# Layer 1: the sorted scores turned inside the projection and the halves merged at once; layer 0: the next batch's queries copied ahead of the last result

## The diff under test

In layer 0 the copies of a batch's queries move into a function `queries`, called for the next batch before the last result of this one is awaited; the queries in `QB` are stored by even and odd batches, so that the place is a multiple of the loop's counter. In layer 1 the transposes of `SORTED` move from after the projection into unit 12, ahead of its seventh of eight k-steps, the reversal matmuls to right after that unit, and they now fill both partition halves, so that one merge over 128 partitions replaces two over 64 and a copy. The load of the pages that reuse the ring slot of `b_in` 4 waits for the last rotation as well.

```diff
--- before.py
+++ after.py
@@ -469,6 +469,8 @@
                     for pr in range(4):
                         for what, cache in (("kb", cache_b_k), ("vb", cache_b_v)):
                             s = place((what, pr))
+                            if item((what, pr))[0] == item(("b_in", 4))[0] + SLOTS:
+                                sp.wait_ge(*at("rotated1", 3))
                             for bb in range(2):
                                 for j in range(NPAGE):
                                     pg = page_id(2 * pr + bb, j)
@@ -1161,7 +1163,22 @@
                                            ident[0:n, 0:n])
                     ins.then_inc(S("token_turn_mm"), 1)
 
-            def unit(n):
+            def sorted_turn():
+                pe.wait_ge(*at("sorted", SEL_SAMPLE // 8))
+                for c in range(2):
+                    ins = pe.transpose(PS[:, 7, 128 * c:128 * c + 128], SORTED[:, 128 * c:128 * c + 128], ident)
+                ins.then_inc(S("sort_mm"), 1)
+
+            def sorted_reverse():
+                pe.wait_ge(*at("sort_evac", 1))
+                for c in range(2):
+                    for half in range(2):
+                        ins = pe.matmul(PS[NS * half:NS * half + NS, 6, 128 * c:128 * c + 128],
+                                        TURNED_SORTED[:, 1 - c, NS * (1 - half):NS * (1 - half) + NS], cst("reversal"),
+                                        start=True, stop=True)
+                ins.then_inc(S("sort_mm"), 1)
+
+            def unit(n, between=lambda: None):
 
                 j, t = B_UNITS[n]
                 t0, rows = TILES[t]
@@ -1184,6 +1201,8 @@
                     pe.wait_ge(*at("qkv_evac1", n - 1))
                 wt = ring[:, s, 0:KD * w].rearrange("p (k n) -> p k n", k=KD)
                 for k in range(KD):
+                    if k == 6:
+                        between()
                     for p0, p1, c0, c1 in pieces(t, w):
                         ins = pe.matmul(PS[p0:p1, B_BANK[n], 0:c1 - c0], XT[:, k, t0:t0 + rows], wt[:, k, c0:c1],
                                         start=(k == 0), stop=(k == KD - 1))
@@ -1316,7 +1335,11 @@
             for m in range(2):
                 query_chunk("pi", m, OFF_QI + m * 128)
             for n in range(10, 14):
-                unit(n)
+                if n == 12:
+                    unit(n, sorted_turn)
+                    sorted_reverse()
+                else:
+                    unit(n)
                 for u in range(2 * (n - 10), 2 * (n - 10) + 2):
                     prompt_index_scores(u)
             unit(14)
@@ -1408,16 +1431,6 @@
             prompt_stages(1, 0)[0]()
             pe.wait_ge(*at("bt_evac_act", 6))
 
-            pe.wait_ge(*at("sorted", SEL_SAMPLE // 8))
-            for c in range(2):
-                ins = pe.transpose(PS[:, 4, 128 * c:128 * c + 128], SORTED[:, 128 * c:128 * c + 128], ident)
-            ins.then_inc(S("sort_mm"), 1)
-            pe.wait_ge(*at("sort_evac", 1))
-            for c in range(2):
-                ins = pe.matmul(PS[0:NS, 5, 128 * c:128 * c + 128], TURNED_SORTED[:, 1 - c, NS:P], cst("reversal"),
-                                start=True, stop=True)
-            ins.then_inc(S("sort_mm"), 1)
-
             for b in range(DB):
                 batch_b(b)
 
@@ -1764,6 +1777,9 @@
             for m in range(2):
                 copy_query_chunk("pi", m)
             for n in range(10, 14):
+                if n == 12:
+                    act.wait_ge(*at("sort_mm", 1))
+                    copy(TURNED_SORTED, PS[:, 7, 0:256].rearrange("p (c r) -> p c r", c=2), "sort_evac")
                 unit(n)
                 for u in range(2 * (n - 10), 2 * (n - 10) + 2):
                     prompt_index_relu(u)
@@ -1782,8 +1798,6 @@
                 copy(KT[:, 0:4, 128 * t:128 * t + 128], PS[:, t, :].rearrange("p (g c) -> p g c", g=4), "bt_evac_act")
             act.wait_ge(*at("pq1_zero", 1))
             prompt_stages(1, 0)[0]()
-            act.wait_ge(*at("sort_mm", 1))
-            copy(TURNED_SORTED, PS[:, 4, 0:256].rearrange("p (c r) -> p c r", c=2), "sort_evac")
             for b in range(DB):
                 _, exponentials, turned = prompt_stages(1, b)
                 copy_keys(b, 0)
@@ -1920,10 +1934,12 @@
             for c in range(2):
                 for hp in range(2):
 
-                    src = PS[64 * c:64 * c + 64, 0, :].rearrange("p (t h b q) -> p t h b q", t=4, h=2, b=DB)[:, :, hp]
-                    dst = QBA[64 * c:64 * c + 64, :, hp::2, hp * 16 + c * 8:hp * 16 + c * 8 + 8]\
-                        .rearrange("p b t q -> p t b q")
-                    ve.tensor_copy(dst, src).then_inc(S("qb0"), 1)
+                    for odd in range(2):
+                        src = PS[64 * c:64 * c + 64, 0, :].rearrange("p (t h b u q) -> p t h b u q", t=4, h=2, u=2, q=DQ)
+                        dst = QBA[64 * c:64 * c + 64, 4 * odd:4 * odd + 4, hp::2, hp * 16 + c * 8:hp * 16 + c * 8 + 8]\
+                            .rearrange("p b t q -> p t b q")
+                        ins = ve.tensor_copy(dst, src[:, :, hp, :, odd])
+                    ins.then_inc(S("qb0"), 1)
             ve.wait_ge(*at("qkv_mm0", 18))
             ve.wait_ge(*at("qb0", 4))
 
@@ -1934,13 +1950,16 @@
                 ve.tensor_copy(KPG[:, j % 2, 4:8, :], PS[:, (2 * j + 1) % 4, :].rearrange("p (k n) -> p k n", k=4))\
                   .then_inc(S("kt_evac_dve"), 1)
 
-            def batch_a(b, par):
+            def queries(b, par, place):
+
+                ve.tensor_copy(QCUR[:, par].rearrange("p h r -> p (h r)"), QB[:, bass.ds(place * 256, 256)])\
+                  .then_inc(S("qcur"), 1)
+                ve.tensor_copy(PSM[0], QKV[:, 0:2, bass.ds(b * 128, 128)]).then_inc(S("qchunk"), 1)
+
+            def batch_a(b, par, i):
                 scores, weights, outputs = prompt_stages(0, b)
                 stages = {1: lambda: scores(0), 2: lambda: (weights(0), scores(1)), 3: lambda: weights(1),
                           4: lambda: outputs(0)}
-                ve.tensor_copy(QCUR[:, par].rearrange("p h r -> p (h r)"), QB[:, bass.ds(b * 256, 256)])\
-                  .then_inc(S("qcur"), 1)
-                ve.tensor_copy(PSM[0], QKV[:, 0:2, bass.ds(b * 128, 128)]).then_inc(S("qchunk"), 1)
                 ve.tensor_copy(QZ[:, 1, :], KTF[:, bass.ds(b * TOK, 256)]).then_inc(S("qchunk"), 1)
                 for j in range(NPAGE):
                     if j >= 2:
@@ -1958,6 +1977,7 @@
                 outputs(1)
                 for j in range(2):
                     copy_page(b + 1, j)
+                queries(b + 1, 1 - par, i + (1 if par else 4))
                 ve.wait_ge(*at("exp_done0", b + 2))
                 link(ve.reciprocal(RC[:, par:par + 1], SUMS[:, par:par + 1]))
                 link(ve.tensor_tensor(RC[:, par:par + 1], RC[:, par:par + 1], SGN, ALU.mult))
@@ -1968,12 +1988,13 @@
             ve.wait_ge(*at("places_zeroed", 128))
             ve.sem_inc(S("kt_evac_dve"), 2)
             ve.sem_inc(S("o0_evac"), 1)
+            queries(0, 0, 0)
             for j in range(2):
                 copy_page(0, j)
             with ve.Fori(0, DB // 2) as i:
                 loop(i, 10 + 12)
-                batch_a(i * 2, 0)
-                batch_a(i * 2 + 1, 1)
+                batch_a(i * 2, 0, i)
+                batch_a(i * 2 + 1, 1, i)
             loop_end(DB // 2)
 
 
@@ -2303,18 +2324,17 @@
             ve.wait_ge(*at("sort_mm", 2))
 
 
-            first, second = SORTED[0:NS, :], PS[0:NS, 5, 0:SEL_SAMPLE]
-            taken, other = PICK[0:NS, 0:SEL_SAMPLE], PICK[0:NS, SEL_SAMPLE:2 * SEL_SAMPLE]
-            for rank, (values, least, ties) in enumerate((
-                    (first, LEAST[0:NS], TIES[0:NS]), (second, small[0:NS, 150:151], small[0:NS, 151:152]))):
-                link(ve.tensor_tensor(taken, first, second, ALU.is_ge if rank == 0 else ALU.is_lt))
-                link(ve.tensor_scalar(other, taken, -1.0, PICKED, ALU.add, ALU.mult))
-                link(ve.tensor_tensor(taken, taken, values, ALU.mult))
-                link(ve.tensor_tensor(other, other, taken, ALU.add))
-                link(ve.tensor_reduce(least, other, AX.X, ALU.min))
-                link(ve.tensor_scalar(other, other, least, None, ALU.is_equal))
-                link(ve.tensor_reduce(ties, other, AX.X, ALU.add))
-            link(ve.tensor_copy(small[NS:P, 148:150], small[0:NS, 150:152]))
+            taken, other = PICK[:, 0:SEL_SAMPLE], PICK[:, SEL_SAMPLE:2 * SEL_SAMPLE]
+            for half, keep in enumerate((ALU.is_ge, ALU.is_gt)):
+                rows = slice(NS * half, NS * half + NS)
+                ins = ve.tensor_tensor(taken[rows], SORTED[rows, :], PS[rows, 6, 0:SEL_SAMPLE], keep)
+            link(ins)
+            link(ve.tensor_scalar(other, taken, -1.0, PICKED, ALU.add, ALU.mult))
+            link(ve.tensor_tensor(taken, taken, SORTED, ALU.mult))
+            link(ve.tensor_tensor(other, other, taken, ALU.add))
```

(3 more changed lines are left out.)

## The computation

```python
def _diff_attention(q, k, v, lam, q_pos):            # layer 0
    ...
        s = jnp.einsum('bqhcd,bkhcd->bhcqk', bq, k).astype(F32) * (HD_A ** -0.5)
        p = jax.nn.softmax(jnp.where(mask, s, -jnp.inf), axis=-1)
        a = p[:, :, 0] - lam * p[:, :, 1]
        return jnp.einsum('bhqk,bkhe->bqhe', a.astype(v.dtype), v)

def _dsa_attention(q, k, v, qi, ki, wi, q_pos):      # layer 1
    n_sel = min(TOPK_MAX, nk // 4)
    ...
        dots = jnp.einsum('bqhd,bkd->bqhk', bqi, ki).astype(F32)
        score = jnp.einsum('bqh,bqhk->bqk', bwi.astype(F32) * idx_scale, jax.nn.relu(dots))
        score = jnp.where(mask[None], score, -jnp.inf)
        _, idx = lax.top_k(score, n_sel)
        ...                                          # softmax attention over the selected positions
```

## Where the time went without the edit

| | before |
|---|---|
| median of 3 runs | 1387.71 us (1387.58 to 1388.55) |
| profiled execution, its own time | 1387.57 us |
| span of the profiled execution | 1385.9 us |
| mean granted TensorE clock | 0.952 |
| busy, PE / DVE / ACT / POOL | 1226.8 / 483.7 / 345.9 / 89.9 us |

### One profiled run, no edit

The page is one execution under the profiler, slowest core; times in us unless marked ns, Lnnn a source line. Parts: engine busy times, 40 slices in busy tenths (PEclk is TensorE's granted clock), DMA queues, the critical chain, the costliest instruction groups (busy, mean ns, idle before and its releaser), DMA issues.

```text
span 1385.9 us, 21400 instructions
## 1 busy us (share of the span) xinstructions
PE 1226.8 (89%) x7403; PEld 623.3 (45%) x7404; DVE 483.7 (35%) x1048; ACT 345.9 (25%) x755; POOL 89.9 (6%) x155
## 2 busy tenths in 40 slices
PE   8998888888969999988799983999978999988885
PEld 3445666665533333333355442665553333333332
DVE  1012545554441011111551947444252111111154
ACT  1112434344011121111123232555211111211111
POOL 2000000000100000000412240000100000000010
PEclk9998999999979999999899995999988999999988
DMA  9864989958539799999735102436645989999831
GB/s 346 362 228 147 353 331 356 347 225 299 179 155 396 291 403 399 402 401 404 241 99 189 60 12 69 122 119 237 219 182 186 383 304 405 402 402 400 298 120 39
DMA packets 144224, 364.30 MB, mean 263 GB/s; under 512 B 14832, under 2 KB 31248, under 8 KB 138784
## 3 DMA queue, kind: packets, MB, share of 16 engines
q1 hardware_dynamic: 134128, 327.74, 63.7%
q0 software_dynamic: 7344, 26.83, 5.5%
q10 hardware_dynamic: 2688, 8.91, 1.7%
HBM read 341.48 MB, written 21.97 MB: 262 GB/s over the span
## 4 chain that ended last, share of the span: by engine, by line
PE 62%; SPq 9%; DVE 8%; DMA 4%; issue 3%; ACT 3%; POOL 0%; DVEq 0%; ACTq 0%; POOLq 0%
PE PS L990 11%; SPq L422 8%; PE PS L1011 6%; PE PS L1188 5%; PE PS L1145 5%; PE PS L903 5%; PE PS L934 5%; PE PS L793 4%; DMA ring<-in_moe_w_up 3%; PE PS L847 2%; PE PS L806 2%; PE PS L1395 1%; PE PS L993 1%; PE PS L1356 1%; PE PS L973 1%
## 5 line engine op out<-in xcount | busy, mean ns | idle before, releaser
L990 PE MATMUL PS<-ring,QKV 128*64 128x512 f32 (+1 forms) x512 | 227.9, 593 | 22.3 <-DMA ring<-in_moe_w_up 18.5
L993 PE MATMUL PS<-ring,QKV 128*64 128x512 f32 (+1 forms) x512 | 228.0, 594 | 0.0
L1445 ACT ACTIVATE QKV<-PS 128x512 f32<-128x512 f32 (+4 forms) x180 | 95.1, 528 | 372.4 <-PE PS L1011 106.1
L990 PEld LDWEIGHTS PS<-ring,QKV 128*64 128x64 f32 (+1 forms) x512 | 70.4, 140 | 165.2 <-issue 157.6
L1011 PE MATMUL PS<-ring,QKV 128*64 128x512 f32 (+1 forms) x512 | 123.8, 598 | 0.2
L934 PE MATMUL PS<-X,QKV 128*64 128x512 f32 x432 | 103.3, 613 | 3.1 <-DVE QKV L2155 3.1
L2164 DVE TENSOR_TENSOR QKV<-QKV,PS 64x512 f32<-64x512 f32 (+1 forms) x32 | 21.8, 680 | 228.5 <-ACT QKV L1608 228.5
L702 PE MATMUL PS<-ring,XT 128*128 128x512 f32 (+1 forms) x320 | 87.7, 489 | 0.0
L2169 DVE COPY QKV<-PS 64x512 f32<-64x512 f32 (+1 forms) x32 | 22.2, 693 | 186.4 <-PE PS L1011 186.4
L1445 ACT ACTIVATE KP<-PS 128x512 f32<-128x512 f32 (+1 forms) x114 | 64.5, 579 | 81.0 <-PE PS L793 51.0
L1445 ACT ACTIVATE XT<-PS 128x512 f32<-128x512 f32 (+4 forms) x128 | 50.9, 447 | 122.2 <-PE PS L669 57.4
(11 more groups left out here) (318 smaller groups left out, 1437.5 us busy)
## 6 DMA issues: line engine op xcount, KB each, us to landing
ring<-in_moe_w_gate SPq DMA_DIRECT2D x64, 1024.0 KB, 14.4
ring<-in_moe_w_up SPq DMA_DIRECT2D x64, 1024.0 KB, 14.5
ring<-in_moe_w_down SPq DMA_DIRECT2D x32, 2048.0 KB, 15.6
ring<-in_cache_a_k SPq DMA_DIRECT2D x64, 512.0 KB, 6.8
ring<-in_cache_a_v SPq DMA_DIRECT2D x64, 512.0 KB, 7.4
ring<-in_a_w_in SPq DMA_DIRECT2D x5, 2048.0 KB, 24.3
places<-OR POOLq DMA_DIRECT2D x8, 1024.0 KB, 16.9
ring<-in_ple_gate_w SPq DMA_DIRECT2D x4, 2048.0 KB, 17.3
```

The source lines that it names most:

```text
L990: ins = pe.matmul(PS[0:m, 0, :], XE[:, k, 0:m], wg[:, k, :], start=(k == 0), stop=(k == KD - 1))
L993: ins = pe.matmul(PS[p1:p1 + m, 1, :], XE[:, k, 0:m], wu[:, k, :], start=(k == 0), stop=(k == KD - 1))
L1445: ins = act.activation(dst, src, ACT.Copy) if scale is None else \
```

## On the chip

The kernel now needs 1.4% less time.

The change makes the kernel faster: 1367.49 us median (1365.48 to 1370.96, four runs) against 1387.64 us (1386.96 to 1388.55), 20.15 us less, a ratio of 0.9857 with a 95% interval of 0.9836 to 0.9878. The forecast was 1367.0 us, in a range of 1361 to 1374. The profiled execution is the slowest of the four, 1370.96 us.

The account below looks back on a forecast made before the run. TensorE was taken to bound the batches of layer 0 and VectorE to set the end in layer 1. Savings of 7.7 + 13 = 20.7 us gave 1367.0 us, with a range of 1361 to 1374.

Parts of the forecast that it names:

- The main cause: Layer 1: VectorE idles 20.76 us for the turned rows after its sort; the change moves the wait to TensorE.
- A stall of 6.1 us: Layer 1, unit 12: TensorE reaches the seventh k-step at 807.9 and stalls some 6.1 us there.
- 1.8 us for the transposes and the reversal: Layer 1: transposes and reversal, now inside the projection, add 1.8 us on TensorE.
- 2.5 us for a slower clock: Layer 1: allowance of 2.5 us for TensorE's slower clock after standing idle.
- The case that the forecast named as the worst: TensorE slow after its stall, 36 matmuls 15.5 us more, layer 0 gives nothing: about 1390 us; chance of slower 0.02.
- 1.1 us for each of seven boundaries: Layer 0: query copies made ahead save 1.1 us at each of seven gaps between batches, 7.7 us.
- The step that failed: Last sum, 7.7 + 13 = 20.7 us: layer 1's 13 us counted whole in the end time.
- the 13 us of layer 1: Layer 1: the start of the batches moves from 859.5 to 846.5, 13 us sooner.

## Review

### Why the prediction came out so near

**The main cause held.** The change gains because VectorE no longer idles 20.76 us, with the sample's scores sorted, until TensorE turns them after the projection; the prompt's own maxima and the first batch stood behind that wait. The forecast moved the wait to TensorE, into unit 12 of the projection, and let layer 1 bring its first masked scores 13 us sooner; the traces show 14.1 us. Experiments on one chip split the gain: the kernel before took 1385.75 us there, with the layer-0 part alone 1378.25, with the single merge added but the rows still turned after the projection 1376.03, and with everything 1367.10. In the traces the 14.1 us are 2.0 that come with the layer-0 part (VectorE's wait is 18.77 us there), 2.65 of the single merge, whose chain falls from 6.0 to 3.4 us, and 9.4 of the early turn. By the medians the single merge is worth 2.2 us and the early turn 8.9. That the early turn keeps 8.9 us, though the batches behind it take 4 to 6 us of its 9.4 back, fits the traces only in part: the traced execution with the late turn, 1372.88 us, is 3 us faster than the three others of that kernel, and the runs do not show why.

**The stall and the clock.** A stall of 6.1 us was forecast at the seventh k-step of unit 12, 1.8 us for the transposes and the reversal, and 2.5 us for a slower clock. The stall was 7.71 us, since the projection had come forward 1.6 us against the sort; transposes and reversal took 1.74. Behind the stall the granted clock was 0.59 for 6.9 us, a mixture of 1.2 and 2.4 GHz, and full again after that:

```profile
804.50:811.40 6.90, 6.87 (x23) 3.90 (x24) 2.34 (x6) 1.77 (x5) 0.00 (x0) 0.59 0.00 0
811.40:826.00 14.60, 14.60 (x41) 7.08 (x40) 10.21 (x25) 4.62 (x11) 4.81 (x8) 1.00 0.00 1
```

The four matmuls left of the unit took 3.41 us instead of the 1.72 that they take at full clock (four of sixteen that take 6.87), and the eight matmuls of the index scores behind them 1.73 instead of 1.31: 2.1 us in all. The case that the forecast named as the worst, TensorE slow for all 36 matmuls left of the projection, did not come. The Trainium skill, "TensorE: Matmul & The Clock Gate", section "What's actually happening", describes two levels of the clock, 1.2 and 2.4 GHz. The factor of two between 3.41 and 1.72 us agrees with it.

**Layer 0.** The gain comes from copying the next batch's queries ahead: before, TensorE stood 1.24 us between two batches while VectorE scaled the result and then copied the queries. The forecast counted 1.1 us for each of seven boundaries, 7.7 us, and the values' matmuls, first batch to last, come 7.6 us closer together, 172.7 to 165.1 us. It gave the first batch nothing; that one's values start 2.0 us sooner, and 0.8 to 3.3 us in the traces of the other kernels with this part. It lost a pause of 1.2 us before its first query, and the granted clock rose sooner; the runs do not show why. The same 11 us at its start, before and then after:

```profile
125.40:136.40 11.00, 9.75 (x67) 7.01 (x68) 4.43 (x13) 2.94 (x8) 0.00 (x0) 0.53 0.66 215
```

```profile
125.40:136.40 11.00, 9.36 (x97) 7.57 (x98) 7.10 (x21) 3.88 (x11) 0.00 (x0) 0.84 0.57 194
```

In the measured time the layer-0 part alone saves 7.5 us.

**The step that failed** is the last of the sum 7.7 + 13 = 20.7 us: that the 13 us of layer 1 reach the end whole. The forecast looked at what starts the batches, not at what feeds them. Their stretch grew from 125.9 to 131.1 us, which takes 5.2 of the 14.1 us back in the profiled execution (129.7 us, 3.8 taken back, in a second trace of the same kernel). The key and value pages are issued one after another by SyncE, 1.09 us each, 32 for two batches: 34.9 us, where TensorE needed 29.9 us for two batches before (the same transposes of two successive even batches started at 900.57 and 930.48). So SyncE falls behind all the time, and only its lead, the time by which a page lands before its use, carried it through. The loads of the last three of the four pairs of batches were released by the selection before, at 847.34, and then by the last rotation, at 831.78, 15.6 us sooner, while the batches began 23.6 us sooner. So 8.0 us of lead were lost, and at the last pair's key pages only 6.0 had been left; the issues up to there also took 0.8 us longer. TensorE waits 2.9 us for these pages, and after that runs at a granted clock of 0.72 for 12.3 us: eight value matmuls, nine transposes and the 36 of the sample's values take 6.96 us instead of 4.66, 2.3 us more. Both together make the 5.2. With the rotation's scratch moved out of the ring slot, so that the loads start with the selection, the wait is gone, the stretch takes 124.4 us, and the kernel 1362.76 us, 4.3 less than the change as it is on the same chip.

One page, from one issue to the next, in the chain of waits after (L371 reads the page's number into a register, L478 issues the load):

```profile
914.23 0.33 SPq L478
914.61 0.27 SPq L371
914.90 0.15 SPq L371
915.05 0.05 issue
915.12 0.05 issue
915.32 0.33 SPq L478
```

The Trainium skill, "Perfetto Trace Analysis", section "What 'DMA-bound' means", names the issuing engine's sequencer as one of the things that can bound loads, its track then being solid with issues. Here the sequencer bounds them too, 16 issues in 16.70 us while 119 GB/s were moved over the first 85.8 us of the batches, but its track is not solid with issues: the issue fills 0.33 of each 1.09 us, and the reads of the page's number and the steps between fill the rest.

Over all, layer 0 gave 1.9 us more in the trace than forecast (9.6 for 7.7) and layer 1's start 1.1 more (14.1 for 13), and the batches took 5.2 back, which the forecast had not counted. The span of the profiled execution, the slowest of the four, is 16.6 us shorter than before, as another 1.8 us went behind the batches, where the traces of all six kernels lie within 3.1 us of each other in no order that follows the change; the median is 20.15 us lower. So the nearness of the total, 20.15 to the 20.7 forecast, is in part luck: errors that stand against each other.

### What to carry to other kernels

A wait can be cheaper on another engine, where less of what follows depends on it: here 7.7 us of TensorE standing in mid-projection bought VectorE 12 us of idle time. When a stage comes forward, compare for each stream that feeds it the rate and the lead, and how far its release comes forward: a stream that is slower than its consumer and lives on its lead is the next bound, even where no wait shows before. Scratch rows in a ring slot hold back every load queued behind that slot: here moving two of them was worth 4.3 us.

### What was not expected of the hardware

Issuing one 128 KB page whose number is read from a table took SyncE 1.09 us, of which the issue itself is 0.33. At the 400 GB/s that the experts' columns show, the transfer of such a page would take 0.33 us, an estimate. A wait of 2.9 us on TensorE cost 2.3 us more behind it, at a granted clock of 0.72, nearly as much again.
